# An encoder layer with 32 experts on eight cores: expert weights cast to bf16 in DRAM ahead of their stage

### What is the reference?

```python
# x: (2, 8192, 1024) float32; one layer; 32 experts in 4 groups, d_ff 512
u = rmsnorm(h, norm1_w)
gq, gk, gv, gg, glf, glb, aq, ak, av = split(u @ w_in)
gla_out = bidirectional_gla(gq, gk, gv, gg, glf, glb, ...)   # chunked, both directions
att_out = dilated_attention(aq, ak, av)                      # (128,1), (512,4), (2048,16)
h = h + concatenate([gla_out, att_out]) @ w_out
u = rmsnorm(h, norm2_w)
# top group, then top 2 experts in it, per token; each expert:
#   y = (silu(x @ w_gate[e]) * (x @ w_up[e])) @ w_down[e]
#   w_gate, w_up: (32, 1024, 512), w_down: (32, 512, 1024), all float32
h = h + hierarchical_moe(u, ...)
return rmsnorm(h, final_norm_w)
```

### What was edited?

The weights of experts 3 to 31 are no longer cast when they are loaded. Three DRAM scratch tensors take them as bf16; 87 DMAs from DRAM to DRAM (three an expert) cast them, all in GpSimd's queue: 20 in stage A, 32 in G (two a step), 24 in B, 11 in C. In M the loads read the bf16 copies, through the same queue. The first of them waits until all 87 casts are done. Five pairs of semaphores of stage A's stores are merged into three pairs. The overflow loads (`load_ov`) still read the float32 weights.

```diff
+    NPRE = NEXP - NBUF
+    WGS = dscr("WGS", [NPRE, 128, 4096], BF16)
+    WUS = dscr("WUS", [NPRE, 128, 4096], BF16)
+    WDS = dscr("WDS", [NPRE, 512, D], BF16)
...
-        st_gv, st_gg, st_vs, st_qs, st_ks = sem2("st_gv"), sem2("st_gg"), sem2("st_vs"), sem2("st_qs"), sem2("st_ks")
+        st_gvg, st_qs, st_kvs = sem2("st_gvg"), sem2("st_qs"), sem2("st_kvs")
...
+        def cast(e, m0, m1):
+
+            for m in range(m0, min(m1, 3 * NPRE)):
+                k, t = m // 3, m % 3
+                if t < 2:
+                    src = (ewg, ewu)[t][NBUF + k].rearrange("(p c) n -> p (c n)", c=8)
+                    e.dma_start(out=(WGS, WUS)[t][k], in_=src).then_inc(c_pre, 16)
+                else:
+                    e.dma_start(out=WDS[k], in_=ewd[NBUF + k]).then_inc(c_pre, 16)
...
# pool_A, at the head of each of 32 tiles
+                if n < NTW:
+                    cast(e, 5 * n // 8, 5 * (n + 1) // 8)
...
# pool_G, at the end of each of 16 steps
+                cast(e, 20 + 2 * io, 22 + 2 * io)
...
# pool_B
+                if idx % 8 == 0:
+                    cast(e, 52 + idx // 8, 53 + idx // 8)
...
# pool_C, at the head of each of 16 tiles
+                cast(e, 76 + io, 77 + io)
...
         def load_expert(e, ex):
             b = ex % NBUF
+            if ex >= NBUF:
+                k = ex - NBUF
+                e.dma_start(out=wgb[b].rearrange("p c n -> p (c n)"), in_=WGS[k]).then_inc(ld_wgu[b], 16)
+                e.dma_start(out=wub[b].rearrange("p c n -> p (c n)"), in_=WUS[k]).then_inc(ld_wgu[b], 16)
+                e.dma_start(out=wdb[b], in_=WDS[k].rearrange("(c p) n -> p c n", p=128)).then_inc(ld_wd[b], 16)
+                return
...
                 if ex + NBUF < NEXP:
+                    if ex == 0:
+                        e.wait_ge(c_pre, 16 * 3 * NPRE)
                     load_expert(e, ex + NBUF)
```

More of the change, by code:

```diff
@@ L301, in build_program @@
         c_sp, c_pool, c_win, c_dve, c_zero = sem("c_sp"), sem("c_pool"), sem("c_win"), sem("c_dve"), sem("c_zero")
-        c_zx = sem("c_zx")
+        c_zx, c_pre = sem("c_zx"), sem("c_pre")
         def sp_const(e):
@@ L570, in act_A @@
                         if io > 1:
-                            e.wait_ge(st_gg[b], 16 * (io // 2))
+                            e.wait_ge(st_gvg[b], 32 * (io // 2))
                         e.wait_ge(p_u, U["g", n] + 1)
@@ L596, in act_A @@
                     if n > 1:
-                        e.wait_ge(st_ks[b], 16 * (n // 2))
+                        e.wait_ge(st_kvs[b], 32 * (n // 2))
                     v = bank("ak", n)[:, :].rearrange("p (h d) -> p h d", h=8)
@@ L602, in act_A @@
                     if n > 1:
-                        e.wait_ge(st_vs[b], 16 * (n // 2))
+                        e.wait_ge(st_kvs[b], 32 * (n // 2))
                     e.activation(out=vab[b][:, 0:8, :], in_=bank("av", n)[:, :].rearrange("p (h d) -> p h d", h=8), func=AF.Copy).then_inc(a_av, 1)
@@ L658, in dve_A @@
                         if nown(n - 1) > nown(n - 2):
-                            e.wait_ge(st_gv[b], 16 * (nown(n - 2) // 2 + 1))
+                            e.wait_ge(st_gvg[b], 32 * (nown(n - 2) // 2 + 1))
                     e.tensor_copy(out=vbf[b], in_=bank("v", n)[:, :]).then_inc(d_v, 1)
                     if n > 1:
-                        e.wait_ge(st_vs[b], 16 * (n // 2))
+                        e.wait_ge(st_kvs[b], 32 * (n // 2))
                         e.wait_ge(d_vone, n - 1)
@@ L805, in sp_A @@
                         e.wait_ge(d_v, j + 1)
-                        e.dma_start(out=GV[jo * 128:(jo + 1) * 128, :], in_=vbf[b2]).then_inc(st_gv[b2], 16)
+                        e.dma_start(out=GV[jo * 128:(jo + 1) * 128, :], in_=vbf[b2]).then_inc(st_gvg[b2], 16)
                         e.wait_ge(a_g, jo + 1)
-                        e.dma_start(out=GG[jo * 128:(jo + 1) * 128, :], in_=gbf[b2]).then_inc(st_gg[b2], 16)
+                        e.dma_start(out=GG[jo * 128:(jo + 1) * 128, :], in_=gbf[b2]).then_inc(st_gvg[b2], 16)
                     e.wait_ge(a_av, j + 1)
                     e.wait_ge(d_vone, j + 1)
-                    e.dma_start(out=VS[j * 128:(j + 1) * 128, :], in_=vab[b2].rearrange("p h d -> p (h d)")).then_inc(st_vs[b2], 16)
+                    e.dma_start(out=VS[j * 128:(j + 1) * 128, :], in_=vab[b2].rearrange("p h d -> p (h d)")).then_inc(st_kvs[b2], 16)
                     if is_own(j):
@@ L815, in sp_A @@
                     e.wait_ge(d_rope, R0[j + 1])
-                    e.dma_start(out=KS[j * 128:(j + 1) * 128, :], in_=krb[b2]).then_inc(st_ks[b2], 16)
+                    e.dma_start(out=KS[j * 128:(j + 1) * 128, :], in_=krb[b2]).then_inc(st_kvs[b2], 16)
             for b in range(2):
-                e.wait_ge(st_gv[b], 16 * (NTO // 2))
-                e.wait_ge(st_gg[b], 16 * (NTO // 2))
+                e.wait_ge(st_gvg[b], 32 * (NTO // 2))
                 e.wait_ge(st_qs[b], 16 * (NTO // 2))
-                e.wait_ge(st_ks[b], 16 * (NTW // 2))
-                e.wait_ge(st_vs[b], 16 * (NTW // 2))
+                e.wait_ge(st_kvs[b], 32 * (NTW // 2))
             e.wait_ge(c_zero, 16 * (NROW // 128))
```

### What did one profiled run look like?

How to read it: one execution, slowest core, us unless ns; L and a number is a source line. 1 busy time by engine, 2 the same in 40 slices (tenths; PEclk the granted TensorE clock), 3 DMA queues, 4 the chain that set the end, 5 groups by cost and what they waited for, 6 DMA issues and landing times.

```text
span 2144.0 us, 32406 instructions; the slowest of 8 cores (2119.9 to 2144.0 us)
## 1 busy us (share of the span) xinstructions
PE 1254.8 (59%) x10108; PEld 789.7 (37%) x10108; DVE 884.4 (41%) x1772; ACT 680.1 (32%) x1467; POOL 565.7 (26%) x634
## 2 busy tenths in 40 slices
PE   1788888875122235743578406866777667777500
PEld 0344454432011124532355204544444444454300
DVE  1335555644111224991222516433343333433246
ACT  1455555653233349871222101111111111111022
POOL 1224444421000013421111152433333333333100
PEclk9899999998555559975666658988888888888755
DMA  9543333340321111109832043999999999999498
GB/s 189 128 128 113 113 116 113 118 136 22 118 75 55 58 32 39 53 2 175 185 102 89 30 178 67 191 199 192 188 190 190 188 192 190 188 191 193 105 290 336
DMA packets 148417, 292.45 MB, mean 136 GB/s; under 512 B 34166, under 2 KB 79350, under 8 KB 138012
## 3 DMA queue, kind: packets, MB, share of 16 engines
q0 software_dynamic: 63040, 134.81, 35.6%
q1 hardware_dynamic: 85212, 155.59, 23.8%
HBM read 508.57 MB, written 104.03 MB: 286 GB/s over the span
## 4 chain that ended last, share of the span: by engine, by line
PE 31%; DMA 30%; ACT 12%; issue 11%; DVE 8%; POOL 5%; SPq 1%; POOLq 1%; ACTq 1%; DVEq 0%
DMA YT<-arena 19%; PE p_pf L426 7%; DMA arena<-YT 4%; PE p_pf L1592 3%; PE p_pf L1604 3%; PE p_pf L446 2%; DMA arena<-w_in 2%; DMA arena<-MG 2%; DMA arena<-GV 2%; PE p_pf L1236 2%; ACT arena L1104 2%; PE p_pf L1218 2%; PE p_pf L1220 1%; ACT arena L507 1%; PE p_pf L1616 1%
## 5 line engine op out<-in xcount | busy, mean ns | idle before, releaser
L1592 PE MATMUL p_pf<-arena 128*128 128x192 bf16 x2048 | 214.9, 272 | 168.7 <-DVE arena L1759 132.3
L426 PE MATMUL p_pf<-arena 128*128 128x512 bf16 x1024 | 269.9, 415 | 9.5 <-DMA arena<-w_in 9.5
L1592 PEld LDWEIGHTS p_pf<-arena 128*128 128x128 bf16 x2048 | 195.6, 108 | 187.3 <-issue 175.7
L1680 ACT ACTIVATE arena<-p_pf 128x192 f32<-128x192 f32 x128 | 42.0, 331 | 418.0 <-PE p_pf L1592 231.6
L426 PEld LDWEIGHTS p_pf<-arena 128*128 128x128 bf16 x1024 | 99.8, 104 | 126.6 <-issue 41.1
L1507 POOL DMA_INDIRECT arena<-ewg,arena x30 | 31.2, 1040 | 413.7 <-PE p_pf L1643 381.0
L1104 ACT ACTIVATE arena<-p_pf,arena 128x512 bf16<-128x512 f32 x192 | 128.6, 839 | 15.0 <-PE p_pf L1053 14.2
L1604 PE MATMUL p_pf<-arena 128*128 128x512 bf16 x480 | 131.1, 434 | 2.1 <-DVE arena L1759 1.2
L1766 DVE TENSOR_TENSOR arena<-arena,p_pf 128x512 bf16<-128x512 f32 x30 | 73.0, 2432 | 104.6 <-PE p_pf L1604 101.2
L895 PE MATMUL p_pb<-arena 128*128 128x128 bf16 x192 | 25.9, 307 | 115.2 <-DVE arena L954 61.4
L1725 DVE SCALAR_TENSOR_TENSOR arena<-arena 128x2 f32<-128x2 f32 x32 | 5.4, 170 | 202.2 <-DMA YT<-arena 202.2
(11 more groups left out here) (254 smaller groups left out, 2727.8 us busy)
## 6 DMA issues: line engine op xcount, KB each, us to landing
arena<-ewg POOLq DMA_DIRECT2D x32, 1024.0 KB
arena<-ewu POOLq DMA_DIRECT2D x32, 1024.0 KB
arena<-ewd POOLq DMA_DIRECT2D x32, 1024.0 KB
arena<-xw SPq DMA_DIRECT2D x48, 512.0 KB, 4.7
XB<-arena SPq DMA_DIRECT2D x78, 258.0 KB, 5.5
arena<-YT SPq DMA_DIRECT2D x16, 1024.0 KB, 13.9
arena<-XB SPq DMA_DIRECT2D x62, 258.0 KB
arena<-XB SPq DMA_DIRECT2D x64, 129.0 KB
```

The costliest lines, as they stand in the source:

```text
L426: ins = e.matmul(t[:, 0:c1 - c0], lhsT=xnT[i % 2][:, c, :], rhs=win[:, c, c0:c1], start=(c == 0), stop=(c == 7))
L1592: ins = e.matmul(pf[u % 3][:, t * 256:t * 256 + CAP], lhsT=w[:, c, fc * 128:(fc + 1) * 128], rhs=xT[ex % 2][:, c, :], start=(c == 0), stop ...
```

### How long did it take before?

| | |
|---|---|
| time | 2145.19 us (2142.63 to 2147.95) |
| the profiled execution | 2145.65 us, span of its slowest core 2144.0 us (others from 2119.9 us) |
| busy | PE 1254.8 us (59%), weight loads of PE 789.7, VectorE 884.4, ScalarE 680.1, GpSimd 565.7 |
| granted clock of the eight cores | 0.777 to 0.783 |
| GpSimd's queue (q0) | 134.81 MB, 35.6% of 16 engines' span |
| SyncE's queue (q1) | 155.59 MB, 23.8% |
| share of DMA engines, 40 slices, tenths | 9543333340321111109832043999999999999498 |
| GB/s in the last slice | 336 |
| share of DMA engines, 50 to 350 us, then 350 to 500, 500 to 700, 700 to 900, 900 to 1000, 1000 to 1340 | 0.44, 0.35, 0.23, 0.16, 0.31, 0.43 |
| transfers of XB rows to the core for each of 30 experts | 258 + 129 + 129 + 258 KB |

### What happened to the run time?

New time over old: 1.0464, so slower.

The changed kernel takes 2243.81 us (median of 4 executions, 2237.88 to 2251.1) against 2144.05 us before: ratio 1.0464, 95% interval 1.043 to 1.0498. It is slower by 100 us, where 2120 us was forecast.

What follows compares the result with a forecast made beforehand. Transfers were taken to bound the expert stage, at 23.3 us an expert. From 2145 us, 170 came off there and 145 were added in front (G 95, C 25, w_out 10, A and B 15): 2120 us, 8 in 10 between 2050 and 2200.

Steps and rivals of the forecast that it cites:

- the budget of the engines' idle time: Before the expert stage: 87 casts at about 6.5 us, some 560 us, fit into roughly 830 idle us, though not evenly.
- A and B together were given 15 us: Stages A and B, in front of the expert stage: the casts add 15 us to both together.
- G would pay about 6 us a step for its round trips: Stage G: loads of GV stand on the chain beside casts; 6 us on each of 16 steps, 95 us.
- the expert stage was bound by transfers and would fall to PE's pace: Expert stage: transfers set 23.3 us an expert; halved weight reads bring 29 experts to 17.5 us each.
- The term of 170 us: Expert stage: 29 experts each 5.8 us shorter, 170 us removed.
- full engines would cost C and w_out 35 us: Stage C and the w_out load: full DMA engines add 25 us on C and 10 us on w_out.
- The 10 us for a later w_out: The w_out load: it comes later because of the casts, adding 10 us.
- The forecast's own way to the other side: Casts delay G's small loads and leave a backlog before w_out and first expert loads: 220 us added, 170 removed, 2195 us.

Runs made afterwards that it cites:

- small rows: Changed kernel with all 87 casts kept, scratch rows padded (1024 numbers of 1056) so no cast packet lands over 2 KB: 2235.2 us, 1.0355 of the kernel before.

### Why was the prediction wrong?

The prediction took 170 us off the expert stage and put 145 us on the stages in front: 95 on G (the GLA output in 16 short steps), 35 on C (w_out and routing), 15 on A (input projection) and B (attention) together. It came to 2120 us. The kernel takes 2244 us. The main cause of the loss is the 87 casts from DRAM to DRAM: with all but three left out and the same bf16 loads the kernel took 1953.33 us, a ratio of 0.9055 to the kernel before, against 1.0464 with all of them, so they cost about 300 us in all. On core 3 the stages in front became 261 us longer, where 145 was forecast; the rest lies in the expert stage, which took 594 us on its slowest core and with three casts 549.

The forecast for the kernel was 25 us less; core 3 took 126 us more. The gap of 151 us is made up of 76 us in A and B (91 lost, 15 forecast), 31 us in the expert stage (139 gained, 170 forecast), 27 us in G, 13 us in C and 4 us at the end.

- The step that failed is the budget of the engines' idle time: a cast was taken to cost 6.5 us of all engines, 87 casts some 560 us, which "fits overall" into 830 idle us, and so A and B together were given 15 us. A lost 3 us on core 3, B 87. Two things were wrong in it. It was summed over the stages: at its own price B's 24 casts, 156 us, would just have filled the 157 us that B's engines idled. And the price was too low. It came from casting loads into the core, which read 2.1 MB in DRAM and write nothing there, while a cast from DRAM to DRAM moves 3.15 MB: a cast took 8.9 us in B and 8.8 in a stage A filled with casts, and 24 of them are 214 us. Replaced by bf16 copies, which read half, they gave back 56 of B's 87 us. With half of the casts in each stage B grew by 14 us, and all 44 cost 68 us, less than a quarter of what 87 cost.
- Even at 8.9 us a cast the sum is only a lower bound. With the stage's own transfers it makes 248 us for B (measured 280), 344 for G (369), and about 660 for A with G's 32 casts moved there (777): A grew by 266 us, 8.3 us for each of the 32. In B the missing part shows in one wait. The strided loads of VS, in SyncE's queue, landed up to 103.8 us after their issue (12.5 before), and PE idled 43 us for one of them.
- That G would pay about 6 us a step for its round trips: right in kind, somewhat small. It paid 122 us, 7.6 a step, with the 128 KB load of GV, for which every step waits, at about 10 us instead of 2.2. With G's casts alone in the kernel G took 390 us and B and C were untouched, so the loss is G's own; with one cast a step it grew by 30 us. Whether the two casts in flight hold the load up by their place, or G is simply as long as its DRAM bytes take (it ran at 325 GB/s of reads and writes, B at 331), is not separated.
- That the expert stage was bound by transfers and would fall to PE's pace: right. Its DMA share fell from 1.00 to 0.72. The term of 170 us was too small for what the loads give alone (core 3's stage went from 733 to 507 us with three casts) and too large for what the slowest core got with all casts (594 us, 139 us less). On that core PE paused once more in the 64 up matmuls of an expert, for about 1.5 us with no wait that the profile shows; over 32 experts that is about 48 of the 87 us between 507 and 594. The other die's four cores took 507 us in the same execution.
- That full engines would cost C and w_out 35 us: 48 us, right in size. The 10 us for a later w_out were not part of it, for that load waited 17 us after and 18 before.
- That large packets stand in the way of the small loads, a guess formed after the result, holds for B's loads and not for G's. With no packet of a cast over 2 KB the kernel took 2235.2 us. G was longer, 404 us; in B the loads of VS landed in at most 41.4 us, but the casts fell behind, and GpSimd waited 60.7 us for its queue at the gate of B's end.

Reads and writes in DRAM came to (3 x 24.12 + 4.72) / 233 us = 331 GB/s on core 3 in B. The Trainium skill gives about 358 GB/s as a core's share when both cores of a pair stream ("HBM Reference", Specifications); that is near the trace's number. That the memory which cores share is what ran out is an inference: no run had other cores idle.

The forecast's own way to the other side (220 us added) named the hold-up in G rightly. Its backlog was to fall in front of w_out, where none was; the cost fell within B, and it was 80 us short of what was added.

### What carries over to other kernels?

Work that is moved into idle transfer time has to be budgeted stage by stage against that stage's own idle time, at the price it has when all cores do it at once, and for a copy from DRAM to DRAM that price has to cover what it reads as well as what it writes. The sum tells which stage overflows, and by at least how much: 20 casts cost stage A 3 us, 32 more cost 266 us. A stage of short round trips pays before its engines are full: one cast a step made the load of GV take about 4 us instead of 2.2 and cost G 30 us.

### What was not expected of the hardware?

- The same packet of a cast (21.8 KB landed) took 2.05 us in B at half of the casts and 2.96 us at all of them.
- With 2 KB packets in place of 21.8 KB ones the load of GV took 9.2 to 13.8 us instead of 8.4 to 11.4, while the slowest load of VS landed in 41.4 us instead of 103.8.
- Once it was no longer bound by transfers, the expert stage differed by die: 507 us on four cores and 534 to 549 us on the other four with three casts, and the slower die was another one in the run with all casts.
- At a gate GpSimd waits for its DMA queue: 60.7 us in the run with small rows, 15 us at the end of G in the changed kernel, 3.5 us where no casts were left in it.
